# Sample attention: first keys turned ahead of the last prompt product, an output chunk in four parts, two more places for cached values

## What was changed

- PE's transposes of the first sample's keys become a helper `keys_turned`. For sample 0 it is called in the last step of the prompt loop, ahead of the last `attend`; for the others in the old loop. ACT's and DVE's copies of sample 0's keys are made in steps 38 and 39 of their prompt loops, ahead of the last `mv_hi` and `mv_lo`.
- Chunk 1 of the first output product is issued in four parts: k-steps 0 to 2 behind chunk 0, 3 and 4 behind the transposes of `p_s`, 5 and 6 behind the value products, and 7 behind the transposes of the result.
- The values of samples 4 and 5 go to a new tile `v_late`, over the area of `kt_s`, issued when all scores are through (`ss_ready` at 8). The values of samples 6 and 7 become blocks 14 and 15 of the ring and wait for `so_ready` 1 and 2. The values of samples 0 to 3 are blocks 10 to 13 with the same waits as before. The ring so counts 16 blocks, not 18; the arrivals of samples 4 and 5 count on `xres_in[0]` and `xres_in[1]`, and the later wait on these is raised by 16.

```diff
--- before.py
+++ after.py
@@ -409,6 +409,7 @@
     kt_hi = at("kt_hi", [P, KT, N_MEM], Q[1] + 32768, F32R)
     kt_lo = at("kt_lo", [P, KT, N_MEM], Q[1] + 40960, F32R)
     kt_s = at("kt_s", [P, 2, KT, N_MEM], Q[1] + 32768)
+    v_late = at("v_late", [P, 2, MT * D_MODEL], Q[1] + 32768)
     v_hi = at("v_hi", [P, MT, D_MODEL], Q[1] + 49152, F32R)
     v_lo = at("v_lo", [P, MT, D_MODEL], Q[1] + 57344, F32R)
     ptm = at("ptm", [P, DEC_B, 2 * HEADS * N_SAMPLE], Q[1] + 49152)
@@ -534,12 +535,19 @@
 
     def operand_in(i, r):
 
-        return bulk_in[r], 16 * (len(range(r, 18, 4)) + i + 1)
+        return bulk_in[r], 16 * (len(range(r, 16, 4)) + i + 1)
 
     def late_source(p, j):
         if p in (2, 3):
             return xs_tile(2 * j + 1)[:, HALVES[p - 2]]
         return x_res[:, 2 * j, HALVES[1 if p == 7 else 0]]
+
+    def cached_values(b):
+
+        if b in (4, 5):
+            return v_late[:, b - 4, :], (xres_in[b - 4], 32)
+        n = 10 + b if b < 4 else 8 + b
+        return kvring[:, n % 4, :], (bulk_in[n % 4], 16 * (n // 4 + 1))
 
     def sample_half(h):
 
@@ -898,13 +906,20 @@
 
 
         def kv_load(n):
-            if n < 2:
-                src = kv_dram[n]
-            else:
-                name = "cache_mem_k" if n < 10 else "cache_mem_v"
-                src = a[name][0, (n - 2) % 8].rearrange("m h d -> m (h d)")
+            src = kv_dram[n] if n < 2 else a["cache_mem_k"][0, n - 2].rearrange("m h d -> m (h d)")
             sp.dma_start(kvring[:, n % 4, :].rearrange("p (m d) -> p m d", m=MT),
                          src.rearrange("(m p) d -> p m d", p=P)).then_inc(bulk_in[n % 4], 16)
+
+        def values_load(b):
+            dst, (sem, count) = cached_values(b)
+            if b in (4, 5):
+                sp.wait_ge(ss_ready, DEC_B)
+            elif b < 4:
+                sp.wait_ge(ks_t, b + 5)
+            else:
+                sp.wait_ge(so_ready, b - 5)
+            sp.dma_start(dst.rearrange("p (m d) -> p m d", m=MT),
+                         a["cache_mem_v"][0, b].rearrange("m h d -> m (h d)").rearrange("(m p) d -> p m d", p=P)).then_inc(sem, 16)
 
         sp.wait_ge(kv_stored, 8 * 16)
         for n in range(4):
@@ -915,16 +930,16 @@
                 sp.wait_ge(ready[(N_Q + 7) % 2], (N_Q + 7) // 2 + 1)
             kv_load(n)
         square(S_XO, w_sq["w_xo"], 0, 2)
-        for n in (5, 4, *range(6, 18)):
+        for n in (5, 4, *range(6, 10)):
             if n == 4:
                 sp.wait_ge(pv_ready, 16)
             elif n == 5:
                 sp.wait_ge(at_vl, 1)
-            elif n < 14:
+            else:
                 sp.wait_ge(ks_t, n - 5)
-            else:
-                sp.wait_ge(so_ready, n - 13)
             kv_load(n)
+        for b in range(DEC_B):
+            values_load(b)
         square(S_XO, w_sq["w_xo"], 2, 8)
         def raw_load(block, u):
 
@@ -1620,6 +1635,16 @@
                               start=(mt == 0 and e == 0), stop=(mt == 1 and e == 2))
             mm.then_inc(pv_ready, 1)
 
+        def keys_turned(b):
+
+            n = 2 + b
+            pe.wait_ge(bulk_in[n % 4], 16 * (n // 4 + 1))
+            for kt in range(KT):
+                for mt in range(MT):
+                    mm = tr(PS[:, kt // 2, (2 * (kt % 2) + mt) * P:(2 * (kt % 2) + mt + 1) * P],
+                            kvring[:, n % 4, mt * D_MODEL + kt * P:mt * D_MODEL + (kt + 1) * P], ident[:, :])
+            mm.then_inc(ks_t, 1)
+
         for u in range(32 + 4):
             if u + 3 < 32:
                 score(u + 3)
@@ -1633,6 +1658,9 @@
                     mm = tr(PS[:, 4 + u % 2, mt * P:(mt + 1) * P], probs[:, u % 4, mt * P:(mt + 1) * P],
                             ident[:, :])
                 mm.then_inc(pt_ready, 1)
+            if u == 35:
+                pe.wait_ge(e_ready, 32)
+                keys_turned(0)
             if u in ATTEND:
                 attend(*ATTEND[u])
 
@@ -1650,18 +1678,10 @@
                                   kt_s[:, b % 2, d, :], start=(b == 0 and dt == 0), stop=(b == 7 and dt == 1))
             mm.then_inc(ss_ready, 1)
 
-        pe.wait_ge(e_ready, 32)
-        for b in range(DEC_B):
-            n = 2 + b
-            pe.wait_ge(bulk_in[n % 4], 16 * (n // 4 + 1))
-            if b >= 1:
-                pe.wait_ge(ks_a, b)
-                pe.wait_ge(ks_d, b)
-            for kt in range(KT):
-                for mt in range(MT):
-                    mm = tr(PS[:, kt // 2, (2 * (kt % 2) + mt) * P:(2 * (kt % 2) + mt + 1) * P],
-                            kvring[:, n % 4, mt * D_MODEL + kt * P:mt * D_MODEL + (kt + 1) * P], ident[:, :])
-            mm.then_inc(ks_t, 1)
+        for b in range(1, DEC_B):
+            pe.wait_ge(ks_a, b)
+            pe.wait_ge(ks_d, b)
+            keys_turned(b)
             if b == 1:
                 pe.wait_ge(o_lo, 16)
                 pe.wait_ge(pt_lo_done, 32)
@@ -1670,14 +1690,16 @@
         sample_scores(DEC_B - 1)
 
         product_chunk(N_XO, S_XO, 0, mv_hi, mv_lo)
+        product_chunk(N_XO, S_XO, 1, mv_hi, mv_lo, kts=range(0, 3))
         pe.wait_ge(sm_p, 1)
         for pair in range(2):
             for mt in range(MT):
                 mm = tr(sample_turned(pair, mt), p_s[:, pair * N_MEM + mt * P:pair * N_MEM + mt * P + P], ident[:, :])
         mm.then_inc(sm_t, 1)
+        product_chunk(N_XO, S_XO, 1, mv_hi, mv_lo, kts=range(3, 5))
         for b in range(DEC_B):
-            n = 10 + b
-            pe.wait_ge(bulk_in[n % 4], 16 * (n // 4 + 1))
+            values, arrived = cached_values(b)
+            pe.wait_ge(*arrived)
             if b == 0:
                 pe.wait_ge(sm_pt, 1)
             for pair in range(2):
@@ -1686,10 +1708,10 @@
                         j = 2 * h + mt
                         v0 = mt * D_MODEL + h * HEAD_DIM
                         mm = mmul(PS[sample_half(h), 4 + pair, 0:HEAD_DIM], ptm[:, b, j * N_SAMPLE:(j + 1) * N_SAMPLE],
-                                  kvring[:, n % 4, v0:v0 + HEAD_DIM], start=(b == 0 and mt == 0),
+                                  values[:, v0:v0 + HEAD_DIM], start=(b == 0 and mt == 0),
                                   stop=(b == 7 and mt == 1))
             mm.then_inc(so_ready, 1)
-        product_chunk(N_XO, S_XO, 1, mv_hi, mv_lo)
+        product_chunk(N_XO, S_XO, 1, mv_hi, mv_lo, kts=range(5, 7))
         pe.wait_ge(so_copied, 1)
         for pair in range(2):
             for dt in range(2):
@@ -1697,6 +1719,7 @@
                         ident[:, :])
         mm.then_inc(so_t, 1)
 
+        product_chunk(N_XO, S_XO, 1, mv_hi, mv_lo, kts=range(7, 8))
         pe.wait_ge(so_lo, 1)
         product_chunk(N_XO, S_XO, 2, mv_hi, mv_lo).then_inc(ready[N_XO % 2], 1)
         product(N_XO + 1, S_XO + 1, mv_hi, mv_lo)
@@ -2249,7 +2272,16 @@
             act.wait_ge(at_t, g + 1)
             copy(flat(kt_hi[:, 2 * g:2 * g + 2, :]), PS[:, K_BANKS[g], :]).then_inc(at_kh, 1)
         scale = HEAD_DIM ** -0.5
+        def keys_copied(b):
+
+            act.wait_ge(ks_t, b + 1)
+            if b >= 2:
+                act.wait_ge(ss_ready, b - 1)
+            copy(flat(kt_s[:, b % 2, 0:4, :]), flat(PS[:, 0:2, :])).then_inc(ks_a, 1)
+
         for v in range(32 + 7):
+            if v == 38:
+                keys_copied(0)
             if v < 32:
                 act.wait_ge(mx_ready, v + 1)
                 if v >= 4:
@@ -2275,11 +2307,8 @@
                 copy(pt_hi[G % 2][:, :, c0:c0 + P],
                      PS[:, 4 + u % 2, 0:2 * P].rearrange("p (m t) -> p m t", m=2)).then_inc(pt_hi_done, 1)
 
-        for b in range(DEC_B):
-            act.wait_ge(ks_t, b + 1)
-            if b >= 2:
-                act.wait_ge(ss_ready, b - 1)
-            copy(flat(kt_s[:, b % 2, 0:4, :]), flat(PS[:, 0:2, :])).then_inc(ks_a, 1)
+        for b in range(1, DEC_B):
+            keys_copied(b)
         act.wait_ge(sm_mx, 1)
         for pair in range(2):
             nc.scalar.activation(p_s[:, pair * N_MEM:(pair + 1) * N_MEM], PS[:, 4 + pair, 0:N_MEM], ACT.Exp,
@@ -3121,8 +3150,17 @@
             v.tensor_tensor(q3[:, :, DEC_L * b:DEC_L * (b + 1)], mv_hi[:, :, s0:s0 + DEC_L].bitcast(F32),
                             mv_lo[:, :, s0:s0 + DEC_L].bitcast(F32), ALU.add).then_inc(qm_ready, 1)
 
+        def keys_copied(b):
+
+            dve.wait_ge(ks_t, b + 1)
+            if b >= 2:
+                dve.wait_ge(ss_ready, b - 1)
+            v.tensor_copy(flat(kt_s[:, b % 2, 4:8, :]), flat(PS[:, 2:4, :])).then_inc(ks_d, 1)
+
         row_max(0)
         for w_ in range(32 + 8):
+            if w_ == 39:
+                keys_copied(0)
             if 1 <= w_ <= 32:
                 k = (w_ - 1) % 4
                 dve.wait_ge(e_ready, w_)
@@ -3147,11 +3185,8 @@
                                 PS[:, 4 + u % 2, 0:2 * P].rearrange("p (m t) -> p m t", m=2),
                                 pt_hi[G % 2][:, :, c0:c0 + P].bitcast(F32), ALU.subtract).then_inc(pt_lo_done, 1)
 
-        for b in range(DEC_B):
```

(8 more changed lines are left out.)

## The computation

```python
def cross_attend(h, k, v, w_q, w_o):
    q = (h @ w_q).reshape(Bn, L, N_XHEADS, XHEAD_DIM)
    s = jnp.einsum('blhd,bmhd->bhlm', q, k).astype(jnp.float32) * (XHEAD_DIM ** -0.5)
    p = jax.nn.softmax(s, axis=-1).astype(v.dtype)
    o = jnp.einsum('bhlm,bmhd->blhd', p, v).reshape(Bn, L, D_MODEL)
    return o @ w_o
...
x = x + m                                        # the mixer's output
x = x + cross_attend(rmsnorm(x, norm_x_g), mem_k, mem_v, w_xq, w_xo)
x = x + sq_relu_mlp(rmsnorm(x, norm_ffn_g), w_ff1, w_ff2)
```

## The kernel as it stood

| | us |
|---|---|
| median of 3 runs | 2184.64 |
| lowest and highest run | 2183.22, 2189.39 |
| own time of the profiled execution | 2182.45 |
| span of the profiled execution | 2180.7 |
| PE busy | 2108.5 |
| DVE busy | 1391.5 |
| POOL busy | 806.4 |
| ACT busy | 679.5 |

### One profiled run, no edit

How to read it: one execution, slowest core, us unless ns; L and a number is a source line. 1 busy time by engine, 2 the same in 40 slices (tenths; PEclk the granted TensorE clock), 3 DMA queues, 4 the chain that set the end, 5 groups by cost and what they waited for, 6 DMA issues and landing times.

```text
span 2180.7 us, 35690 instructions
## 1 busy us (share of the span) xinstructions
PE 2108.5 (97%) x14648; PEld 2055.0 (94%) x14648; DVE 1391.5 (64%) x1641; ACT 679.5 (31%) x1087; POOL 806.4 (37%) x580
## 2 busy tenths in 40 slices
PE   6999999999999999999999998998999999999997
PEld 5998899999999999999999976898999999999997
DVE  5558899689434343467664363479888886864763
ACT  5332222134333333011121181124333333433334
POOL 3014100012544444445454412355544444544541
PEclk9999999999999999999999999999999999999999
DMA  8522342212333325454511216322444439644322
GB/s 237 152 80 87 104 141 75 66 57 91 120 101 100 120 81 212 132 203 153 169 38 49 94 33 221 110 95 75 164 141 139 157 106 334 225 155 153 112 72 83
DMA packets 230384, 274.63 MB, mean 126 GB/s; under 512 B 9688, under 2 KB 182744, under 8 KB 228167
## 3 DMA queue, kind: packets, MB, share of 16 engines
q1 hardware_dynamic: 214134, 248.79, 35.2%
q10 hardware_dynamic: 15841, 23.66, 3.0%
q0 software_dynamic: 256, 0.01, 0.0%
HBM read 196.40 MB, written 76.49 MB: 125 GB/s over the span
## 4 chain that ended last, share of the span: by engine, by line
PE 84%; DVE 9%; ACT 2%; DMA 2%; issue 2%; ACTq 0%; POOL 0%; SPq 0%; DVEq 0%
PE PS L1267 35%; PE PS L1546 15%; PE PS L1741 14%; PE PS L1796 14%; DVE slots_d L2575 1%; PE PS L1619 1%; DMA raw_A<-in_w_ff 1%; DVE opnd L3179 1%; PE PS L1336 1%; DVE w_lo L2598 1%; PE PS L1298 1%; PE PS L1662 1%; PE PS L1649 1%; PE PS L1688 1%; PE PS L1384 1%
## 5 line engine op out<-in xcount | busy, mean ns | idle before, releaser
L1741 PE MATMUL PS<-opnd,slot 128*128 128x272 f32 x2688 | 341.0, 289 | 4.9 <-DVE opnd L3179 1.8
L1741 PEld LDWEIGHTS PS<-opnd,slot 128*128 128x128 f32 x2688 | 339.5, 189 | 6.2 <-issue 3.1
L1796 PE MATMUL PS<-opnd,slot 128*128 128x272 f32 x2640 | 333.9, 288 | 5.6 <-DVE opnd L3179 4.6
L1796 PEld LDWEIGHTS PS<-opnd,slot 128*128 128x128 f32 x2640 | 332.0, 188 | 6.5 <-DVE opnd L3179 5.3
L1117 POOL TENSOR_TENSOR slot<-raw_A,slot 128x512 fp32r<-128x512 f32 x160 | 241.5, 1517 | 238.0 <-ACT slot L1826 237.6
L1082 POOL TENSOR_TENSOR w_hi<-w_raw,ones 128x512 fp32r<-128x512 f32 x86 | 112.3, 1306 | 318.6 <-PE PS L1267 214.8
L1546 PE MATMUL PS<-g_opnd,g_slot 128*128 128x272 f32 x1536 | 196.3, 288 | 3.0 <-DVE g_opnd L2811 2.8
L1546 PEld LDWEIGHTS PS<-g_opnd,g_slot 128*128 128x128 f32 x1536 | 194.1, 188 | 3.6 <-POOL g_slot L1117 2.4
L1267 PE MATMUL PS<-h_hi,w_hi 128*128 128x364 f32 x744 | 167.7, 334 | 6.1 <-DVE w_lo L2598 5.8
L1267 PE MATMUL PS<-h_hi,w_lo 128*128 128x364 f32 x744 | 164.6, 330 | 0.0
L1267 PE MATMUL PS<-h_lo,w_hi 128*128 128x364 f32 x744 | 164.6, 330 | 0.0
(11 more groups left out here) (378 smaller groups left out, 3912.7 us busy)
## 6 DMA issues: line engine op xcount, KB each, us to landing
hid_scratch<-stage SPq DMA_DIRECT2D x16, 1904.0 KB, 6.6
opnd<-hid_scratch SPq DMA_DIRECT2D x56, 544.0 KB, 6.1
tmp<-hid_scratch SPq DMA_DIRECT2D x32, 544.0 KB, 3.9
w_raw<-in_w_in SPq DMA_DIRECT2D x32, 512.0 KB, 4.1
g_raw_A<-in_w_in SPq DMA_DIRECT2D x64, 256.0 KB, 4.7
raw_A<-in_w_ff SPq DMA_DIRECT2D x64, 256.0 KB, 3.1
raw_A<-in_w_ff SPq DMA_DIRECT2D x32, 512.0 KB, 5.2
branch_scratch<-oring ACTq DMA_DIRECT2D x16, 544.0 KB, 2.7
```

The costliest lines, as they stand in the source:

```text
L1741: mm = mmul(product_of(u, p)[:, c, :], w, x[:, HC * c:HC * c + HC], start=(j == 0 and e == 0), stop=(j == PAIRS - 1 and e == 2))
L1796: mm = mmul(product2_of(t)[:, c, :], w, x[:, part, HC * c:HC * c + HC], start=(j == 0 and e == 0), stop=(j == 2 * PAIRS - 1 and e == 2))
```

## A guess before measuring

PE was taken as the bound, busy 97% of the span, so only its idle or slow time could be won. Gains of 7.97 us up to chunk 2 plus 1.1 made 9.1, taking 2184.64 to 2175.5 us; range 2172.7 to 2179.0.

## On the chip

Change in run time: -0.44%.

The changed kernel takes 2173.86 us in the median of 5 runs (2172.73 to 2177.84), the kernel before, now with 5 runs, 2184.64 (2181.88 to 2189.39). The medians lie 10.8 us apart; the ratio estimated from all these runs is 0.9956, 95% interval 0.9939 to 0.9972, so 9.6 us faster (6.1 to 13.3). The forecast was 2175.5.

The account below looks back on a forecast made before the run.

Parts of the forecast that it names:

- Part one: First keys turned ahead of the last prompt product: 2.94 us won less a new load wait of 1.8, giving 1.1.
- the landing of the third keys' block: Load of the third sample's keys, issued after the last prompt product: taken as 5.6 us, between 4.9 and 7.1.
- the row of a backlog: Profile row of an earlier load with blocks ahead and behind, landing in 7.1 us; upper bound for the third keys.
- Part two: Output chunk 1 in four parts covers PE's waits around the value products; waits of 0.4 and about 0.95 us stay.
- the third part: Six products of output chunk 1 behind the value products, taking 1.12 us and covering the copy of p_s.
- Part three: Two more places for cached values end load waits; value products take 14.1 us against 19.25, 5.15 less.
- The sum: Chunk 2 starts 7.97 us sooner; with the keys' reordering 9.1 us won, ends 6.6 and 10.6, reaching the kernel's end.
- 3.0 us of half clock: Share of the value products' 5.15 us gain, from stretches of 2.8 and 3.2 us at half speed.
- the new wait: PE's wait for the third sample's keys to load, before their transposes: 1.8 us, bounds 1.1 and 3.3.
- The clock rival: Clock falls after a long wait for the third keys; 6.1 us won, 2178.5 us; chance 0.14.
- given back later: Rival: w_xo's later products wait for POOL's splits or DVE's residual work; 3 us won, 2181.6 us; chance 0.06.
- The third: Rival: clock stays at 1.2 GHz from the third keys to the last scores, costing 24.4 us; 2199.9 us; chance 0.03.

Follow-up runs that it names:

- held follower: Changed kernel with the load of block 6 held back until block 4, the third sample's keys, has landed; one run, 2174.75 us.
- exchanged version: Changed kernel with the ring places (blocks 4 and 5) of the third and fourth samples' keys exchanged; 2172.67 us, ratio 0.9950; again 2173.18, 0.9952.
- second comparison: Changed kernel timed once more, beside the exchanged version on one chip; 2175.45 us, ratio 0.9963 to the kernel before.
- places alone: Kernel before with only the new tile, loads and wait counts for cached values; 2181.17 us, ratio 0.9989; again, one run, 2180.42.
- chunk alone: Kernel before with only output chunk 1 issued in four parts, keys and cached values as before; 2179.70 us, ratio 0.9984.
- third keys late: Changed kernel with the load of the third sample's keys issued one turning later, by one more wait on SP; one run, 2179.55 us.

## Review

### Why the prediction was right, and where it missed

**Part one.** Forecast 1.1 us, measured 1.86 (36.24 to 34.38). The reordering gave what was worked out: second keys 3.6 us after the first, measured 3.52. The step that missed is a term, the landing of the third keys' block: 5.6 taken, 4.8 measured, and so the wait was 1.10, not 1.8. I had let the row of a backlog (7.1 us) pull the estimate up. The other bound, the row with nothing ahead (4.9), gave 1.1, and the held follower shows that it was the one to take. The Trainium skill's rule, set beside that choice in the prediction (DMA: Bandwidth & Descriptors, Queues, rings and completion order), gave 1.1 too.

**Part two.** From chunk 0: values at +7.53 (7.59 forecast), the wait before them 0.32 (0.4), the wait before chunk 2 0.92 (0.95), the third part 1.10 (1.12). The cover held at each place.

**Part three.** Values 13.97 us (14.1 forecast), no load wait, clock 1.00 in all four profiled executions of the changed kernel and the exchanged version. S2 came to 24.61 (24.82).

**The sum.** 9.1 us forecast; the stage gave 10.0 between the first profiled executions of the two kernels, 8.8 between the second ones (67.82 to 59.02), and timing gave 9.6 and, in the second comparison, 8.1 by the ratios. The shift reached the end. The six idle times that the prediction lists are not all of the stage: they are 8.93 of the 10.46 us that PE is idle in 1300 to 1380. Most of the rest is a wait of 1.17 for ACT's probs at 1304.43, which the change doesn't touch.

**What the sum hid.** It booked 3.0 us of half clock as if it belonged to the kernel before. It belonged to one execution: the second profiled execution of the same kernel lost only about half of it. Without the clock, S2 can be split from executions that are at 1.00 throughout it. From places alone to the whole change it goes from 27.51 to 24.61, so chunk 1 in parts is worth 2.9 us, where the forecast's terms give 2.8 (4.08 less 1.12 behind the values, less 0.14 ahead of them). From chunk alone to the whole change it goes from 27.53 to 24.61, so the places are worth 2.9 in load waits (the 2.03 listed for the chunk alone, and some 0.2 at each of the four waits, which the tail of the record ahead hides); the forecast's 5.15 for them was 2.2 of waiting and 3.0 of half clock.

**The clock behind the new wait.** That the clock stayed up there is in part luck. The forecast wait was 1.8 us, and the prediction set it between a wait of 1.78, with no fall, and one of 2.00, with a fall. The same trace has a third case further on, which it left out: a wait of 1.84, and the stretch behind it:

```profile
1473.52 4.67 PE L1741 MATMUL PS<-opnd,slot 128*128 128x272 f32 x23 [1.84 <-DVE opnd L3179]
```
```profile
1474.00:1477.00 3.00, 3.00 (x16) 3.00 (x15) 2.97 (x5) 1.97 (x5) 0.00 (x0) 0.50 0.01 3
```

This wait, 1.82 to 1.84, stands in all twelve profiled executions, and in nine of them the clock fell within 1.5 us after it. The work around it is other work, but a wait of 1.8 before the third keys could well have brought the half clock too, and a chance of 0.14 was low for it. The mis-sized landing made up for that: the real wait was 1.10.

**The rivals.** The clock rival didn't happen, at a wait of 1.10; at 3.35 it did, at twice its price. Nothing was given back later (803.7 and 804.5 us from chunk 2 to the end before, 804.7 and 803.4 after). The third, a clock that stays low through the loop, was seen only for 6.9 us, of a loop of some 24, after a wait that the change doesn't have. The forecast's own list of what would show it right asked for a clock of 1.00 throughout the stage, and that is what stands in 1304 to 1376.

### What to carry to other kernels

Idle time of PE in a chain of short waits is best filled with products that wait for nothing, cut to the length of each wait, and the price of a wait may be more than itself: book the half clock behind it apart, as a cost that some executions pay. When a buffer is the reason why a load is late, look first whether another block of the same ring is free sooner and can take its turn. When a saving is smaller than the spread between executions, read it in the stage, between two events of the same engine, and not at the end of the span.

### What the runs showed of the hardware

- The granted clock differs between executions of one program: with the same two waits of 1.2 and 1.3 us it fell in three executions of five, and in the first 100 us of the kernel before it was 1.00 in one execution and 0.93 in another.
- Behind a wait of 1.82 to 1.84 us further on it fell in nine executions of twelve; in the three others it fell behind a later wait of 2.44 or 2.45, which in the nine was 1.77 to 1.79 and had no fall behind it.
- The low stretch at the wait of 3.35 us lasted 6.9 us, 6.0 of them steady work; after 1.2 and 1.3, or after 2.0, it was about 3.
- A block of 1 MB with nothing ahead of it landed in 4.8 to 5.0 us (changed kernel, follower held, third keys late), whether another one was issued 0.4 us behind it or not; the one behind it took 7.0 in the changed kernel.
